# Two transformer blocks on one core: layer loops of ScalarE and VectorE written out, and the order around the mixer's output tiles changed

## What was changed

ACT's and DVE's loop over the two layers is written out in Python (TensorE's, SyncE's and GpSimd's loops stay), and ACT's split of the next layer's first FFN tile goes ahead of the post norm of the layer before. Branch tiles go through in another order, so that the first two need only the first half of the inputs. ACT copies a pair of merged strips up right behind its last branch tile, and ahead of the second output tile's split; the first output tile multiplies strips 0 to 5 for both halves of the tokens before it waits for strips 6 and 7. The S5 direct products move behind side tile 0.

```diff
-        NSPLIT, NUPPER, NPARTS = 24, 10, 6
+        NSPLIT, NUPPER, NPARTS = 24, 10, 7
+        BA_ORDER = ((0, 0), (1, 0), (0, 1), (1, 1), (2, 0), (2, 1), (3, 0), (3, 1))
...
+        def split_token_tile(pe, s, T, rnd, outs, uh, ul, last, counts):
...
-            for t in range(TT):
+            for t, ks in ((0, range(6)), (1, range(6)), (0, (6, 7)), (1, (6, 7))) if counts else (
+                    (0, range(KT)), (1, range(KT))):
+                if counts and t == 0:
+                    pe.wait_ge(sem("mix_parts"), counts[0] if ks[0] == 0 else counts[1])
...
@@ TensorE, S5
             pe.wait_ge(sem("s5_mats_ready"), li * 4 + 3)
-            s5_direct_pe(pe)
...
                 side_tile(pe, li, r, 4 * g)
+                if g == 0:
+                    s5_direct_pe(pe)
                 side_tile(pe, li, r, 4 * g + 1)
@@ TensorE, branch and output tiles
+            for i, (n, half) in enumerate(BA_ORDER):
+                if i in (0, 2):
+                    pe.wait_ge(sem("mix_parts"), li * NPARTS + 3 + 2 * half)
+                if half == 0 and n:
+                    pe.wait_ge(sem("bb_read"), li * 4 + n + 1)
...
-            pe.wait_ge(sem("mix_parts"), li * NPARTS + 6)
             for n in range(4):
                 split_token_tile(...,
+                                 (li * NPARTS + 6, li * NPARTS + 7) if n == 0 else None)
@@ DVE
+            for i, (n, half) in enumerate(BA_ORDER):
+                t = slice(2 * n, 2 * n + 2)
+                if half:
                     split_done(dve, li, S_BA + i)
                     v.tensor_tensor(ga[:, t, :], ga[:, t, :], bank(4 + n, 2, TOK), ALU.mult)
                     dve.drain()
                     v.tensor_tensor(ga[:, t, :], ga[:, t, :], gb[:, t, :], ALU.add).then_inc(sem("merged"), 1)
                     dve.drain()
+                if n < 3 or not half:
+                    split_lower(dve, li, S_BA + i + 2, L_BA + i + 2)
+                if half:
+                    ins = lower_parts(dve, li, 7 + n, CL[:, t, :], ga[:, t, :], CH[:, t, :])
+                    if n >= 2:
+                        ins.then_inc(sem("mix_parts"), 1)
+            split_lower(dve, li, S_WOUT + 1, L_WOUT + 1)
@@ ACT
+            for i, (n, half) in enumerate(BA_ORDER):
+                if i < 7:
+                    split_upper(act, li, S_BA + i + 2, L_BA + i + 2, r)
+                if half:
+                    merged_upper(n)
+            split_upper(act, li, S_WOUT + 1, L_WOUT + 1, r)
@@ ACT, layers
-                with act.Fori(0, LAYERS) as li:
+                for li in range(LAYERS):
...
-                    ffn_first_upper(act, L_FFN1, r)
+                    if li == 0:
+                        ffn_first_upper(act, L_FFN1, r)
...
                     ffn_act(act, L_FFN2, r, li * 2 + 1, li * 3 + 4, gains("ffn2_pre_g"))
+                    if li + 1 < LAYERS:
+                        act.wait_ge(sem("tile_mm"), (li * 2 + 2) * NT - 1)
+                        ffn_first_upper(act, L_FFN1, r + ROUNDS)
                     load_sqrt()
@@ DVE, layers
-                with dve.Fori(0, LAYERS) as li:
+                for li in range(LAYERS):
...
                     rms_dve(dve, li * 3 + 2)
+                    multiplied(dve, L_FFN1 - 1, r)
                     ffn_first_lower(dve, L_FFN1, r, li * 2)
```

More of the change, by code:

```diff
@@ L332, in sp_program @@
                     T += 1
[L333 to L336, removed]
+                for n, half in BA_ORDER:
+                    load_tile(sp, T, r, a["w_branch_a_2"][li, half * D:(half + 1) * D, n * W:(n + 1) * W])
+                    T += 1
                 for n in range(4):
@@ L500, in split_feature_tile @@
             ins.then_inc(sem("split_mm"), 1)
-        def split_token_tile(pe, s, T, rnd, outs, uh, ul, last):
+        def split_token_tile(pe, s, T, rnd, outs, uh, ul, last, counts):
             multiplied(pe, T, rnd)
             wh, wl = (w[s % 2].rearrange("p (k n) -> p k n", n=W) for w in (MWH, MWL))
-            for t in range(TT):
+            for t, ks in ((0, range(6)), (1, range(6)), (0, (6, 7)), (1, (6, 7))) if counts else (
+                    (0, range(KT)), (1, range(KT))):
+                if counts and t == 0:
+                    pe.wait_ge(sem("mix_parts"), counts[0] if ks[0] == 0 else counts[1])
                 ts = slice(t * P, t * P + P)
-                for k in range(KT):
+                for k in ks:
                     ins = passes_mm(outs[t], wh[:, k, :], wl[:, k, :], uh[:, k, ts], ul[:, k, ts], False,
-                                    k == 0, k == KT - 1, False)
+                                    k == 0, k == KT - 1, counts is not None)
                 if last and t == 0:
@@ L2498, in ssd_pe @@
             mean(3)
[L2499 to L2508, removed]
-            pe.wait_ge(sem("mix_parts"), li * NPARTS + 6)
+            for i, (n, half) in enumerate(BA_ORDER):
[3 more added lines that the diff above has]
+                    pe.wait_ge(sem("bb_read"), li * 4 + n + 1)
+                h = slice(8 * half, 8 * half + 8)
+                split_feature_tile(pe, S_BA + i, L_BA + i, r, 4 + n, AH[:, h, :], AL[:, h, :], half)
             for n in range(4):
                 split_token_tile(pe, S_WOUT + n, L_WOUT + n, r,
-                                 [bank(2 * t + n // 2, 2, W)[:, n % 2, :] for t in range(TT)], CH, CL, n == 3)
+                                 [bank(2 * t + n // 2, 2, W)[:, n % 2, :] for t in range(TT)], CH, CL, n == 3,
+                                 (li * NPARTS + 6, li * NPARTS + 7) if n == 0 else None)
         def ssd_dve(dve, li, r):
@@ L2594, in ssd_dve @@
             split_lower(dve, li, S_BA + 1, L_BA + 1)
[L2595 to L2601, removed]
+            for i, (n, half) in enumerate(BA_ORDER):
+                t = slice(2 * n, 2 * n + 2)
+                if half:
                     split_done(dve, li, S_BA + i)
-                    t = slice(2 * n, 2 * n + 2)
                     v.tensor_tensor(ga[:, t, :], ga[:, t, :], bank(4 + n, 2, TOK), ALU.mult)
@@ L2668, in merged_upper @@
                 nc.scalar.activation(CH[:, t, :], ga[:, t, :], ACT.Copy).then_inc(sem("mix_upper"), 1)
-            for i in range(8):
-                if i < 6:
+            for i, (n, half) in enumerate(BA_ORDER):
+                if i < 7:
                     split_upper(act, li, S_BA + i + 2, L_BA + i + 2, r)
[L2673 to L2677, removed]
+                if half:
+                    merged_upper(n)
+            split_upper(act, li, S_WOUT + 1, L_WOUT + 1, r)
             split_upper(act, li, S_WOUT + 2, L_WOUT + 2, r)
```

## What the kernel has to compute

```python
for i in range(2):
    f = swiglu(rmsnorm(h, ffn1_pre_g[i]), ffn1_w_gate[i], ffn1_w_up[i], ffn1_w_down[i])
    h = h + 0.5 * rmsnorm(f, ffn1_post_g[i])
    h = h + rmsnorm(mixer(rmsnorm(h, mix_pre_g[i]), ...), mix_post_g[i])
    f = swiglu(rmsnorm(h, ffn2_pre_g[i]), ffn2_w_gate[i], ffn2_w_up[i], ffn2_w_down[i])
    h = h + 0.5 * rmsnorm(f, ffn2_post_g[i])

def mixer(u, ...):
    z, xbc, dt_raw, u5, g_a, g_b = jnp.split(u @ w_in, SPLITS, axis=-1)
    y_a = ssd_branch(z, xbc, dt_raw, ...) @ w_branch_a        # 2048 -> 1024
    y_b = s5_branch(u5, ...) @ w_branch_b                     # 1024 -> 1024
    merged = jax.nn.sigmoid(g_a) * y_a + jax.nn.sigmoid(g_b) * y_b
    return merged @ w_out                                     # 1024 -> 1024
```

## The kernel as it stood

| | before |
|---|---|
| median of runs, us | 3000.09 |
| profiled execution, us | 3004.99 |
| its span, us | 3003.3 |
| mean granted clock | 0.972 |
| TensorE busy, us | 2832.5 (94%) |
| VectorE busy, us | 1219.4 (41%) |
| ScalarE busy, us | 955.3 (32%) |
| DMA, MB | 737.71 |

### One profiled run, no edit

How to read it: one execution, slowest core, us unless ns; L and a number is a source line. 1 busy time by engine, 2 the same in 40 slices (tenths; PEclk the granted TensorE clock), 3 DMA queues, 4 the chain that set the end, 5 groups by cost and what they waited for, 6 DMA issues and landing times. The chain is left out here.

```text
span 3003.3 us, 46100 instructions
## 1 busy us (share of the span) xinstructions
PE 2832.5 (94%) x18389; PEld 2070.1 (69%) x18389; DVE 1219.4 (41%) x1621; ACT 955.3 (32%) x1216; POOL 66.8 (2%) x130
## 2 busy tenths in 40 slices
PE   7989999999999999899899999899799899998998
PEld 5764434343434343499788988899799789888898
DVE  2552111111111111344673745545544764555544
ACT  2321111111111111344413554443543423462543
POOL 3010000000000000000000000100100000000000
PEclk8988999999999999999999999899999999999999
DMA  8577999999999999976334534464765345335452
GB/s 273 194 293 287 418 418 417 418 417 418 417 419 417 418 417 418 356 201 200 115 99 141 155 112 141 139 199 135 200 202 165 102 125 158 121 104 168 162 185 81
DMA packets 321687, 737.71 MB, mean 246 GB/s; under 512 B 14216, under 2 KB 234944, under 8 KB 283664
## 3 DMA queue, kind: packets, MB, share of 16 engines
q1 hardware_dynamic: 316784, 726.71, 66.0%
q0 software_dynamic: 4768, 9.12, 1.3%
HBM read 734.73 MB, written 1.05 MB: 245 GB/s over the span
## 5 line engine op out<-in xcount | busy, mean ns | idle before, releaser
L1472 PE MATMUL ps<-u_upper,w_lower 128*128 128x256 f32 x1984 | 524.3, 284 | 0.9 <-DVEq L2381 0.9
L466 PE MATMUL ps<-arena,ring 128*128 128x256 f32 x2304 | 517.7, 385 | 1.2 <-DVE arena L448 1.2
L466 PEld LDWEIGHTS ps<-arena,ring 128*128 128x128 f32 x2304 | 441.4, 193 | 65.0 <-issue 3.9
L1472 PE MATMUL ps<-u_upper,w_upper 128*128 128x256 f32 x1408 | 401.7, 285 | 3.0 <-DVE u_lower L1880 3.0
L1472 PE MATMUL ps<-u_lower,w_upper 128*128 128x256 f32 x1408 | 400.7, 285 | 0.0
L1874 DVE TENSOR_TENSOR w_lower<-ring,w_upper 128x2048 fp32r<-128x2048 f32 x128 | 293.3, 2292 | 215.9 <-ACT w_upper L1839 215.9
L1509 PE MATMUL ps<-arena 128*64 128x512 f32 x1632 | 365.6, 599 | 14.0 <-DMA arena<-in_exp_w_up 14.0
L1472 PEld LDWEIGHTS ps<-u_upper,w_lower 128*128 128x128 f32 x1984 | 369.2, 193 | 1.7 <-DVEq L2381 1.7
L1625 DVE TENSOR_SCALAR arena<-ps 128x512 f32<-128x512 f32 x34 | 23.5, 692 | 790.8 <-PE ps L1509 790.8
L1839 ACT ACTIVATE w_upper<-ring 128x2048 fp32r<-128x2048 f32 x128 | 244.7, 1911 | 195.8 <-PE ps L1472 195.7
L1509 PEld LDWEIGHTS ps<-arena 128*64 128x64 f32 x1632 | 110.2, 137 | 252.1 <-issue 198.0
(11 more groups left out here) (583 smaller groups left out, 3428.7 us busy)
## 6 DMA issues: line engine op xcount, KB each, us to landing
arena<-in_exp_w_up SPq DMA_DIRECT2D x204, 1024.0 KB, 20.2
ring<-in_exp_w_down SPq DMA_DIRECT2D x136, 1024.0 KB, 22.4
ring<-in_w_in SPq DMA_DIRECT2D x75, 1024.0 KB, 5.8
ring<-in_exp_w_up SPq DMA_DIRECT2D x68, 1024.0 KB, 24.1
ring<-in_ffn_w_gate SPq DMA_DIRECT2D x44, 1024.0 KB, 5.4
ring<-in_ffn_w_up SPq DMA_DIRECT2D x44, 1024.0 KB, 5.4
ring<-in_ffn_w_down SPq DMA_DIRECT2D x44, 1024.0 KB, 4.9
ring<-in_ada_w SPq DMA_DIRECT2D x24, 1024.0 KB, 10.5
```

The costliest lines, as they stand in the source:

```text
L466: ins = nc.tensor.matmul(bank(b, 2, TOK)[:, m, :], w[:, k, m * P:(m + 1) * P], rhs[:, k, :], start=(k == 0 and (part is None or (part == 0 ...
L1472: ins = nc.tensor.matmul(out_, w_ if w_is_lhs else x_, x_ if w_is_lhs else w_, start=start and n == 0, stop=stop and n == 2, skip_group_ch ...
```

## Forecast, written ahead of the run

TensorE, busy 94% of the span, was taken as the bound, so only its waits could pay. Gains of 9 + 12.4 + 5.7 = 27 us gave a forecast of 2973 us, range 2964 to 2986.

## Measured

New time over old: 0.9871, so faster.

| | before | after |
|---|---|---|
| median of runs, us | 3000.28 (4 runs, 2997.66 to 3002.27) | 2960.12 (4 runs, 2958.99 to 2961.09) |
| ratio, 95% interval | | 0.9871 (0.9856 to 0.9887) |
| profiled execution, its span, us | 3004.99, 3003.3 | 2961.03, 2959.4 |
| mean granted clock | 0.972 | 0.981 |
| TensorE busy, us | 2832.5 | 2819.3 |

Both kernels run 18389 matmuls. Yet TensorE is busy 13.2 us less, and it stands idle 30.7 us less (3003.3 - 2832.5 = 170.8 against 2959.4 - 2819.3 = 140.1). Together that is the 43.9 us by which the spans of the two profiled executions differ; the timed medians differ by 40.2, since the profiled execution of the kernel before was a long one (3004.99 us). So there are two gains: waits taken away, and the same matmuls done faster.

The account below looks back on a forecast made before the run.

Parts of the forecast that it names:

- the sum: Whole kernel: the gains at the three places added, 9 + 12.4 + 5.7 = 27 us.
- the three places: TensorE's waits at the layer border (9 us), from branch to output tiles (12.4 us) and in S5 (5.7 us).
- The step from branch to output tiles: Each layer: 7.2 us wait for merged strips goes, new 1 us wait comes; about 6.2 us twice, 12.4.
- The S5 stage: Input products of S5: a side tile in between removes the 2.9 us issue gap; 5.7 us over two layers.
- The cause of the gap: S5 input products behind 128 tiny direct products: 2.9 us "issue" gap; a side tile in between lets the queue refill.
- The border of the layers: Between the two layers, 11.7 us wait: ScalarE's squares to scaling follow x directly; gain 9 us, once.
- The risk named: Both layers: written-out code brought in anew, pauses like the 5.84 us one; about 3012 us, chance of slower 0.03.

Follow-up runs that it names:

- run 18389: Not a label of a run: "run" is a verb here, and both kernels, before and after the change, run 18389 matmuls.
- the first filler: The kernel before with 30 extra unread products between the last branch tile and the first output tile of each layer: 3006.51 us beside 3000.27, ratio 1.002.

## Looking back

### Why the prediction was wrong in size

**The main cause.** The time fell from 3000 to 2960 us because TensorE stands still 30.7 us less, and because the same 18389 matmuls take 13.2 us less busy time at a higher granted clock, 0.981 for 0.972 in the mean. The forecast of 27 us contained the first only. The step that failed is the sum: it priced each wait at its length, and so put the slow clock behind a wait at nothing. A wait of some microseconds cost more than itself when products behind it ran at 1.2 GHz. By the traces the three places gave 17.9 us where the sum had 12.4, 11.2 where it had 5.7, and 7.8 where it had 9: 36.9 us in all.

**The step from branch to output tiles, forecast 12.4 us.** The wait of 7.2 us in each layer vanished, a new one of 0.6 us came (1 had been forecast), so the waits gave 13.2 us. The stretch itself shrank by 17.9 us: from the first branch tile to the first output tile's first product with a lower part from 58.5 to 50.8 us, and on to the next turns from 30.3 to 29.1, in both layers. The order change alone took the kernel from 3000.3 to 2982.0 us. That the difference of 4.7 us is mainly the clock was shown by putting 14 products that nobody reads into the wait of the kernel before: the output tiles started as before, their first 10 us had a granted clock of 1.00 where it had been 0.78, and the work up to the next turns was through 2.1 us sooner in each layer; the kernel took 2993.4 us against 3001.3.

**The S5 stage, forecast 5.7 us.** The 2.9 us gap did go, and did not come back elsewhere. But the stretch from the S5 products to the next projection fell from 146.6 to 140.3 us in the first layer and from 145.1 to 140.3 in the second, 11.2 us; the move alone took the kernel from 3000.3 to 2987.8 us. The rest lay behind the gap: in the first layer of the kernel before, the 35 input products after it took 2.50 us and the two side tiles 15.94, where without a fall of the clock they take 1.38 and 14.08. Here is the same stretch, with the gap still in it, in the kernel that changes only the branch and output tiles (2982.0 us):

```profile
1498.69 1.38 PE L2113 MATMUL ps<-arena 32*128 32x128 f32 x35 [2.41 <-issue]
1500.00 14.08 PE L465 MATMUL ps<-arena,ring 128*128 128x256 f32 x64
```

So, with the products in the order of before, the gap costs 2.3 to 3.0 us each time and, in five of the ten such stretches in the traces, 1.6 to 3.2 us more behind it. Whether the gap brings that fall of the clock, or the small products around it, was not tried apart: the move broke up both. How much of that a single profile shows is luck: the profiled execution of the branch and output change alone, at 2975.9 us the fastest of its four, has two S5 stretches, which that change does not touch, 5.4 us shorter than the kernel before (143.1 and 143.2 us).

The cause of the gap was guessed rightly: instructions run out in an unbroken run of small products. Before, it came after 128 direct and 29 input products. With the two groups exchanged, the gap came after the same count, the 157th, now inside the direct products (2.15 us). The traces also hold the fetch. In each of the twelve gaps of the six kernels that keep the run unbroken, one 16 KB packet of an instruction queue (q8 on the pages) is under way, and TensorE goes on 1.2 to 1.5 us after it has landed: in the first layer of the kernel before the gap lasts from 1499.69 to 1502.65, the packet from 1500.26 to 1501.26. With only the S5 move the packet comes at the same point, 2.5 us after the first of these products (1499.90 to 1500.94); but TensorE is then at work on the side tile, up to 1506.5, and no gap appears. The Trainium skill, "Runtime: NRT & Kernel Launch", section "Instruction fetch mechanics", says that a sequencer streams its instructions in blocks and that crossing a block is mostly hidden. These traces show a case where such a fetch is not hidden, 12 gaps of 1.7 to 3.0 us.

**The border of the layers, forecast 9 us.** The chain from x to its last normalised strip got 9.1 us shorter, and TensorE's wait fell from 11.7 to 2.0 us. Yet the stretch from the layer's start to its mixer's turns fell only from 210.9 to 203.1 us, 7.8. Here the clock took something back. The first 8 us of the FFN, before and then after (PEclk is the granted clock, 1.00 is 2.4 GHz):

```profile
core 0: us, PE busy (x) PEld busy (x) DVE busy (x) ACT busy (x) POOL busy (x), PEclk, DMA share, GB/s
2141.00:2149.00 8.00, 7.81 (x63) 7.71 (x64) 6.54 (x15) 7.94 (x10) 0.00 (x0) 1.00 0.52 143
```

```profile
2112.00:2120.00 8.00, 7.62 (x46) 7.62 (x47) 6.66 (x14) 7.94 (x10) 0.00 (x0) 0.69 0.76 239
```

Before, most of the half clock passed while TensorE was waiting anyway (0.50 from 2130 to 2135, with no matmul), and the FFN began at 1.00. After, TensorE starts sooner and does 46 matmuls at 0.69 where 63 were done; with the loops and the early split alone it did 41 at 0.63. With the written-out loops and the early split alone the kernel took 2991.9 us against 3000.3, so the loops are not what gave the unforecast part, and the waits of the other turns stayed as they were (41.8 - 11.7 = 30.1 us over six, 32.1 - 2.0 = 30.1 after).

What was the pause at the loop's end? ScalarE stood 5.84 us for nothing that the profile shows; with the loop written out its next instruction comes in the same microsecond. The same section of the Trainium skill says that a taken branch to code that isn't at hand stalls for its fetch, and the trace agrees, with 5.84 us on ScalarE. In that pause two 8 KB packets of the other instruction queue, q14, are under way, and the second lands at 2129.33, 0.23 us before ScalarE goes on; after, there is none from x's first residual to its last scaling. Over the whole execution the queue's row (packets, MB, share) went from the first of these lines to the second:

```profile
q14 instruction: 41, 0.34, 0.0%
```

```profile
q14 instruction: 34, 0.28, 0.0%
```

Whose instructions such a packet carries is not recorded. How much of the border's gain is the loop and how much the earlier split was not tried apart.

**What is left over.** The 64-matmul stretch of gated tiles ahead of the state-space part, which the change does not touch, took 15.75 us in the first layer before and 14.06 after, with the same 32 small products ahead of it and no wait:

```profile
1716.59 15.75 PE L466 MATMUL ps<-arena,ring 128*128 128x256 f32 x64
```

```profile
1708.80 14.06 PE L465 MATMUL ps<-arena,ring 128*128 128x256 f32 x64
```

From those small products to the next turns both layers took 20.6 us before and 18.9 after, 3.4 us of the gain; but with the S5 move alone the same stretch took 20.6 us in the first layer and 18.9 in the second, and with the branch and output change alone 22.2 and 18.9. The clock falls there or not from case to case, without a wait, and nothing in these traces says which; that it did not in the kernel after is luck as far as these traces tell. The remaining 3.6 us of the 43.9 (43.9 - 11.2 - 17.9 - 7.8 - 3.4) are spread over the span and are of the size by which executions of the kernel before differ (2993.25 to 3006.18 us).

**The risk named** was fresh pauses in the written-out code. None showed: no wait of TensorE grew by more than 0.7 us, and the packets of q14 became fewer, not more.

### What to carry to other kernels

Where the matrix engine bounds a kernel, price a wait by the stretch behind it too: compare the granted clock and the count of matmuls in the first 10 us after it with a stretch that has no wait. A wait that can't be removed may be filled with products that nobody reads, but only as many as end inside it: 14 gained here (2993.4 us), 30 lost (3006.5 us). A long run of small products can be broken up by a large tile, so that TensorE has work while its next instructions come. A shorter wait need not give its full length, if the slow clock that used to pass in it now meets work.

### What had not been expected of the hardware

After 157 small products in a row, each with its weight load, TensorE stood still for 1.7 to 3.0 us around a 16 KB instruction packet, at the same count in every kernel that kept the run unbroken; with a side tile of 7.2 us in between the packet cost nothing. An f32 product of 128x128 by 128x256 takes two records and about 0.44 us (6.20 us for 14), twice what had been assumed for the first filler. And the granted clock fell behind the same gap of 2.3 to 3.0 us in some executions and not in others.
